# Two gather slots hold the weight chunks of the later projection blocks, and the attention bias keeps its own buffer

## The chip, the cores and the metric

The kernel runs on one core of one Trainium2 chip. The metric is the device time of one execution in microseconds (us); lower is better. The kernel before takes 3186.58 us, the median of 3 runs (3182.06 to 3189.6).

## What is computed

One layer of a decoder step for 1024 prompt tokens and 32 sample tokens: RMSNorm, one input projection (22 chunks of 128 columns), sliding-window attention with a relative-position bias beside a gated linear recurrence (HGRN2), an output projection, and then PEER, a mixture of 16384 one-row experts of which each token picks 8 x 16.

```python
xn = rmsnorm(x, norm_mix_w)
q_a, k_a, v_a, q_h, f_h, i_h, g_h = split(xn @ w_in)
attn = softmax_with_sink(q_a @ k_a.T * scale + rel_bias(dist, table)) @ v_a
h = x + concat(attn, hgrn2(q_h, f_h, i_h, g_h)) @ w_o
hn = rmsnorm(h, norm_ffn_w)
sv, si = top_k(hn @ w_q @ sub_keys, 16)            # two halves per head
fv, fi = top_k(sv[0][:, None] + sv[1][None, :], 16) # per head
act = gelu(einsum('thkd,td->thk', u[eidx], hn))
y = h + einsum('thk,thkd->td', softmax(fv) * act, v[eidx])
```

## The kernel before

The tokens are worked in nine tiles: eight of 128 prompt tokens and one of 32 sample tokens. The kernel runs in periods. In period p three tiles are in work at once: the experts of tile p (called g in the code), the closing norm of tile p - 1 (w), and the front of tile p + 1 and partly p + 2 (f), which is the attention, the recurrence, the output projection and the choice of experts. A period has 128 steps, one for each pick of expert. "Tile 0" below means the stretch in which the rows of tile 0's experts are gathered.

**One pick.** `gather_u` and `gather_v` (on POOL) each fetch, by an indirect DMA, one row of 1024 floats of `peer_u` or `peer_v` for each of the 128 tokens: 128 rows of 4 KB, 512 KB (0.524 MB) in all, into one slot of a ring in `rows`. VectorE multiplies the u row with the normed token and sums it (`dot`, L1680). ScalarE applies Gelu and the gate (`weigh`) and writes a diagonal matrix. TensorE adds the v row, weighted by it, to the sum in PSUM (`add_row`, L1237), and VectorE does so for the first 256 of the columns (`side`, L1691), three steps after the dot. A u slot is free after its dot (semaphore `dots`), a v slot after both `vsum` (TensorE) and `side_sum` (VectorE).

**The ring.** It has 15 slots. `U_SETS` and `V_SETS` say which slots join the u and the v rotation from which tile on, as the buffers that lie under them become free. Before, tile 0 has 5 u and 6 v slots, tiles 1 to 3 have 6 and 6, and tile 4 onward 8 and 7. `ring_table` gives each gather its slot and the earlier pick that it must wait for. POOL issues in one fixed order: u of pick k, then v of pick k - 2 (`V_LAG`). A wait of one gather therefore holds back all that follow it on POOL.

**The projection.** Tokens 0 to 255 are projected before period -1. The rest is done in 44 later blocks (`project_later`, L987): 22 chunks for tokens 256 to 639 and the samples, and 22 for tokens 640 to 1023. `BLOCK_AT` puts 6 of them in period -1 and 16, 8, 7 and 7 into periods 0 to 3, among the picks. Each block needs one chunk of `w_in`, 512 KB, in one of two buffers. In period -1 these buffers are `wp`, slots 12 and 13 of the ring. From period 0 on they are `wp_later`, which lies over `bias`, the attention bias of 8 heads (128 x 2048 floats). `keep_later` (ACT) issues the chunk of block b + 2 when block b is done, but not past the end of a period. The first two chunks of a period are issued by ACT at label 19 of the next tile's front, when the scores of both halves have been masked and so the bias has been read (L738).

**The bias.** Since the chunks overwrite it, SP loads it again from DRAM (`load_bias`, L408, 8 DMAs of 128 KB) once the period's last block is done, for tiles 2 to 5, and `mask_scores` (DVE, L1337) waits for that load.

## Time and profile before

| | before |
|---|---|
| median of 3 runs | 3186.58 us (3182.06 to 3189.6) |
| profiled execution | 3190.91 us, span 3188.8 us |
| granted TensorE clock, mean | 0.971 |
| busy: PE, DVE, ACT, POOL | 81%, 75%, 48%, 65% |
| DMA moved in all | 1214.05 MB, 381 GB/s over the span |
| q0 (gathers): packets' time | 89.2% of 16 engines' span |
| gathers | 1056 of u and 1056 of v |

The span is the time from the first to the last instruction in the profiled execution. A busy share is over the whole span; the DMA share in a window is the mean over the 16 DMA engines and can pass 1 slightly, since packets overlap. "Idle before" of an instruction is the time that its engine stood still, and the name behind the arrow is what ended that.

### The profile page before, as it was taken

How to read it: one execution, taken by the hardware profiler on the slowest of the kernel's cores; microseconds unless marked ns; L12 is line 12 of the kernel's file. 1: busy time of each engine (PE TensorE's matmuls, PEld its weight loads, DVE VectorE, ACT ScalarE, POOL GpSimd, SP SyncE). 2: the span in 40 equal slices, each digit the busy share in tenths (PEclk: the TensorE clock that was granted, in tenths of full speed). 3: DMA queues.
4: the chain of work that ended last, by engine and by line, in shares of the span. 5: the costliest groups of instructions: out<-in, count | busy, mean ns of one | idle time of the engine just before them, and what ended most of it. 6: DMA issues, size and time to landing. Idle time of an engine off the chain costs nothing. (4 is left out here: it accounts for less than half of the span.)

```text
span 3188.8 us, 34779 instructions
## 1 busy us (share of the span) xinstructions
PE 2593.6 (81%) x8357; PEld 1380.7 (43%) x8357; DVE 2397.5 (75%) x5775; ACT 1524.5 (48%) x4133; POOL 2069.0 (65%) x2162
## 2 busy tenths in 40 slices
PE   7997899878977988688967887678767885778967
PEld 6853545445444544354434433343334432443321
DVE  2457777777887877887778878896888778776684
ACT  3415642366346643574346643573348433543333
POOL 1106575666766676667766777767776776676765
PEclk9999999999999999999998999999989999999989
DMA  8519999999999999999999999999999999999998
GB/s 289 196 46 350 361 409 381 412 404 410 400 403 395 410 409 409 388 410 409 407 382 390 401 409 409 394 392 409 409 399 386 405 408 409 367 408 410 409 393 341
DMA packets 360948, 1214.05 MB, mean 381 GB/s; under 512 B 43867, under 2 KB 70460, under 8 KB 359452
## 3 DMA queue, kind: packets, MB, share of 16 engines
q0 software_dynamic: 308288, 1121.46, 89.2%
q1 hardware_dynamic: 24588, 57.77, 4.8%
q10 hardware_dynamic: 27872, 32.61, 2.9%
q8 instruction: 70, 1.15, 0.1%
q14 instruction: 130, 1.06, 0.1%
HBM read 1191.24 MB, written 21.46 MB: 380 GB/s over the span
## 5 line engine op out<-in xcount | busy, mean ns | idle before, releaser
L1237 PE MATMUL ps<-rows,diag 128*128 128x256 f32 (+2 forms) x4224 | 1634.5, 518 | 515.8 <-DMA rows<-in_peer_v,idx 369.3
L1680 DVE CUSTOM_DVE_ANT_0 rows<-rows,ps 128x1024 f32<-128x1024 f32 x1056 | 1281.9, 1214 | 440.2 <-DMA rows<-in_peer_u,idx 437.6
L592 POOL DMA_INDIRECT rows<-in_peer_v,idx x1056 | 1022.3, 968 | 524.1 <-issue 241.0
L576 POOL DMA_INDIRECT rows<-in_peer_u,idx x1056 | 1021.6, 967 | 478.6 <-issue 245.9
L1237 PEld LDWEIGHTS ps<-rows,diag 128*128 128x128 f32 (+1 forms) x4224 | 752.4, 193 | 1269.2 <-issue 816.5
L869 ACT ACTIVATE act_g<-act_g 128x1 f32<-128x1 f32 x1056 | 211.9, 201 | 1196.1 <-DVE act_g L1680 1178.5
L1691 DVE SCALAR_TENSOR_TENSOR resid<-rows,act_g,resid 128x256 f32<-128x256 f32 x1024 | 493.4, 482 | 6.2 <-ACT diag L877 6.2
L877 ACT ACTIVATE diag<-ident,act_g 128x128 f32<-128x128 f32 x1024 | 411.3, 402 | 104.3 <-PE ps L1237 72.5
L873 ACT ACTIVATE act_g<-act_g,gate 128x1 f32<-128x1 f32 x1056 | 311.0, 294 | 34.3
L1116 PE MATMUL ps<-w_sc,r 128*128 128x512 f32 (+1 forms) x576 | 284.4, 593 | 0.9 <-DVE w_sc L1332 0.9
L987 PE MATMUL ps<-rows,bias 128*128 128x384 f32 (+1 forms) x608 | 211.2, 501 | 0.0
L1116 PEld LDWEIGHTS ps<-w_sc,r 128*128 128x128 f32 (+1 forms) x576 | 102.3, 181 | 145.3 <-issue 145.3
L987 PEld LDWEIGHTS ps<-rows,bias 128*128 128x128 f32 x608 | 115.9, 192 | 91.5 <-issue 50.7
L869 ACT ACT_TABLE_LOAD x118 | 151.4, 1283 | 3.1 <-ACT rows L675 1.0
L1099 PE MATMUL ps<-w_o,r 128*128 128x512 f32 (+1 forms) x288 | 142.9, 594 | 0.0
L1064 PE MATMUL ps<-r 128*128 128x128 f32 x512 | 71.9, 284 | 34.4 <-DVE r L1367 34.4
L1064 PEld LDWEIGHTS ps<-r 128*128 128x128 f32 x512 | 65.2, 194 | 70.2 <-DVE r L1367 58.8
L1680 DVE DVE_READ_ACCUMULATOR2_ANT act_g<- 128x1 f32 x1056 | 85.6, 81 | 0.0
L1099 PEld LDWEIGHTS ps<-w_o,r 128*128 128x128 f32 (+1 forms) x288 | 50.5, 181 | 71.4 <-issue 71.4
L1558 DVE MAX8 r<-r 128x8 f32<-128x128 f32 (+1 forms) x198 | 46.3, 275 | 42.3 <-ACT r L783 39.3
L750 ACT ACT_TABLE_LOAD x51 | 65.4, 1283 | 3.7 <-ACT staged L675 2.8
L1420 DVE COPY_PREDICATED a_t<-level_masks,ps 128x512 f32<-128x512 uint8 x64 | 46.2, 722 | 18.9 <-PE ps L1064 18.7
(291 smaller groups left out, 1886.3 us busy)
## 6 DMA issues: line engine op xcount, KB each, us to landing
bias<-in_w_in ACTq DMA_DIRECT2D x38, 512.0 KB, 6.8
rows<-in_peer_u,idx POOLq DMA_INDIRECT x1056, 9.4
rows<-in_peer_v,idx POOLq DMA_INDIRECT x1056, 9.4
r<-proj SPq DMA_DIRECT2D x7, 1344.0 KB, 8.8
w_sc<-in_w_q_t SPq DMA_DIRECT2D x8, 1024.0 KB, 8.5
proj<-staged ACTq DMA_DIRECT2D x41, 192.0 KB, 9.3
rows<-in_w_in POOLq DMA_DIRECT2D x14, 512.0 KB, 3.9
w_o<-in_w_in POOLq DMA_DIRECT2D x10, 512.0 KB, 6.3
```

The lines of the kernel that those rows point to most:

```text
L576: nc.gpsimd.indirect_dma_start(ring[:, slot, :], None, a["peer_u"], bass.IndirectOffsetOnAxis(ap=idx[g % 2][:, k:k + 1], axis=0), engine_s ...
L592: nc.gpsimd.indirect_dma_start(ring[:, slot, :], None, a["peer_v"], bass.IndirectOffsetOnAxis(ap=idx[g % 2][:, k:k + 1], axis=0), engine_s ...
L869: own.mark(nc.scalar.activation(col, col, ACT.Gelu))
L873: own.mark(nc.scalar.activation(col, col, ACT.Copy, scale=gate[g % 2][:, k:k + 1]))
L877: nc.scalar.activation(diag[:, n % DIAGS, 0:m], fold if is_sample(g) else ident[:, :], ACT.Copy, scale=col).then_inc(S["diag_ready"], 1)
L987: last = nc.tensor.matmul((Y[j] if p == -1 else F[2 + j])[:, 0:n], (wp if p == -1 else wp_later)[j][:, d, :], xn[:, d, :], start=(d == 0), ...
L1064: last = nc.tensor.matmul(F[l % 2][:, P * h:P * (h + 1)], lhs[:, h, :], rhs[:, h, :], start=True, stop=True)
L1099: last = nc.tensor.matmul(F[2 + j][0:n, :], mix_t[:, c, 0:n], w_o[:, c, 512 * j:512 * (j + 1)], start=(c == 0), stop=(c == DC - 1))
L1116: last = nc.tensor.matmul(out, hn_t[:, d, 0:n], w_sc[:, 4 * g:4 * g + 4, P * d:P * (d + 1)], start=(d == 0), stop=(d == DC - 1))
L1237: last = nc.tensor.matmul(Y[j][0:m, lo:512], diag[:, n % DIAGS, 0:m], ring[:, slot, 512 * j + lo:512 * (j + 1)], start=(k == 0), stop=(k = ...
L1680: V.tensor_tensor_reduce(ring[:, slot, :], ring[:, slot, :], hn_u, 1.0, 0.0, ALU.mult, ALU.add, col).then_inc(S["dots"], 1)
L1691: V.scalar_tensor_tensor(y, ring[:, slot, 0:SIDE], act_g[:, n % ACTS:n % ACTS + 1], y, ALU.mult, ALU.add)\
```

## The change

The two chunk buffers stay in slots 12 and 13 until the last of the 44 blocks. `wp_later` is gone, the bias is never overwritten before the sample tile, and it is loaded once. The slots 12 and 13 join the rotations only at tile 4: tile 0 then has 4 u and 5 v slots, tiles 1 to 3 have 5 and 5, and tile 4 onward 8 and 7 as before. `keep_later` issues the chunk of block b + 2 across the ends of periods too.

```diff
-U_SETS = {0: (0, 1, 2, 3, 12), 1: (8,), 4: (9, 10)}
-V_SETS = {0: (4, 5, 6, 7, 14, 13), 4: (11,)}
+U_SETS = {0: (0, 1, 2, 3), 1: (8,), 4: (9, 10, 12)}
+V_SETS = {0: (4, 5, 6, 7, 14), 4: (11, 13)}
...
-        wp_later = [bias[:, n * D:(n + 1) * D].rearrange("p (c n) -> p c n", c=DC) for n in range(2)]
...
-                if f >= 2 and f - 2 in BLOCK_AT:
-                    sp.wait_ge(S["block"], blocks_before(f - 1, 0))
-                    load_bias()
...
             def gather_u(g, k):
                 slot, earlier, use = U_SLOTS[PICKS * g + k]
-                if use == 1 and slot in (12, 13):
-                    pool.wait_ge(S["block"], len(BLOCK_AT[-1]))
...
             def keep_later(p, b):
-                if b + 2 < blocks_before(p + 1, 0):
-                    act.dma_start((wp if p == -1 else wp_later)[j], a["w_in"][(b + 2) % CHUNKS]).then_inc(S[f"w_b{j}"], 16)
+                if b + 2 < LATER:
+                    act.dma_start(wp[j], a["w_in"][(b + 2) % CHUNKS]).then_inc(S[f"w_b{j}"], 16)
...
                             exps(f, kv, P if first else 0)
-                            if kv and f and f - 1 in BLOCK_AT:
-                                b0 = blocks_before(f - 1, 0)
-                                for b in (b0, b0 + 1):
-                                    act.dma_start(wp_later[b % 2], a["w_in"][b % CHUNKS]).then_inc(S[f"w_b{b % 2}"], 16)
...
             def mask_scores(f, kv, lo):
-                if f == 0 or f - 2 in BLOCK_AT:
-                    dve.wait_ge(S["bias_in"], 16 * HEADS * max(f, 1))
+                if f == 0:
+                    dve.wait_ge(S["bias_in"], 16 * HEADS)
```

`gather_v` loses the same two lines as `gather_u`, and the matmul of `project_later` reads `wp[j]` in every period.

On POOL, at the start of tile 0's gathers, where the rotations are filled for the first time. Before (L576 is a u gather, L592 a v gather; `dots`, `vsum` and `side_sum` are the semaphores that free a slot):

```order
50 L576 DMA rows<-in_peer_u,idx 128x1024 x2
51 L592 DMA rows<-in_peer_v,idx 128x1024
52 L576 DMA rows<-in_peer_u,idx 128x1024
53 L592 DMA rows<-in_peer_v,idx 128x1024
54 L576 DMA rows<-in_peer_u,idx 128x1024 [waits block]
55 L592 DMA rows<-in_peer_v,idx 128x1024
56 L576 DMA rows<-in_peer_u,idx 128x1024 [waits dots]
57 L592 DMA rows<-in_peer_v,idx 128x1024 [waits proj_out_odd]
58 L576 DMA rows<-in_peer_u,idx 128x1024 [waits dots]
59 L592 DMA rows<-in_peer_v,idx 128x1024
60 L576 DMA rows<-in_peer_u,idx 128x1024 [waits dots]
61 L592 DMA rows<-in_peer_v,idx 128x1024 [waits block]
62 L576 DMA rows<-in_peer_u,idx 128x1024 [waits dots]
63 L592 DMA rows<-in_peer_v,idx 128x1024 [waits side_sum,vsum]
```

And with the change (L570 is the u gather, L584 the v gather):

```order
50 L570 DMA rows<-in_peer_u,idx 128x1024 x2
51 L584 DMA rows<-in_peer_v,idx 128x1024
52 L570 DMA rows<-in_peer_u,idx 128x1024
53 L584 DMA rows<-in_peer_v,idx 128x1024
54 L570 DMA rows<-in_peer_u,idx 128x1024 [waits dots]
55 L584 DMA rows<-in_peer_v,idx 128x1024
56 L570 DMA rows<-in_peer_u,idx 128x1024 [waits dots]
57 L584 DMA rows<-in_peer_v,idx 128x1024 [waits proj_out_odd]
58 L570 DMA rows<-in_peer_u,idx 128x1024 [waits dots]
59 L584 DMA rows<-in_peer_v,idx 128x1024
60 L570 DMA rows<-in_peer_u,idx 128x1024 [waits dots]
61 L584 DMA rows<-in_peer_v,idx 128x1024 [waits side_sum,vsum]
```

The order of the gathers is the same. The first u gather that waits for a dot, and the first v gather that waits for its slot's sums, each stand one gather of their kind earlier (rows 54 and 61 where it was 56 and 63).

On SP, from the load of tile 1's tokens to the closing norm of tile 0. Before:

```order
40 L545 DMA resid<-in_x_prompt 128x1024
41 L468 DMA r<-proj 128x2688
42 L470 DMA k_t<-proj 128x128
43 L408 DMA bias<-skewed 128x256 x8
44 L533 DMA rows<-xn_dram 128x3072
45 L453 DMA r<-in_norm_final 128x1024
46 L455 DMA out_y_prompt<-resid 128x1024
```

And with the change:

```order
40 L541 DMA resid<-in_x_prompt 128x1024
41 L467 DMA r<-proj 128x2688
42 L469 DMA k_t<-proj 128x128
43 L529 DMA rows<-xn_dram 128x3072
44 L452 DMA r<-in_norm_final 128x1024
45 L454 DMA out_y_prompt<-resid 128x1024
```

The eight loads of the bias (L408) are gone, here and at the three later places, and the load of the parked tokens (L533, now L529) follows directly.

## Rows read from the trace of the kernel before

**Rows 1.** Windows, one per tile of gathers (tiles 0 to 4): busy times, PEclk, DMA share, GB/s.

```profile
248.80:621.20 372.40, 328.74 (x1035) 181.25 (x1035) 277.63 (x669) 180.85 (x501) 247.48 (x256) 0.99 1.00 389
621.20:989.10 367.90, 299.32 (x966) 165.40 (x966) 286.94 (x690) 191.78 (x505) 246.70 (x256) 0.98 1.02 405
989.10:1347.00 357.90, 296.56 (x919) 158.11 (x917) 285.11 (x686) 178.88 (x480) 246.94 (x256) 0.97 1.02 401
1347.00:1706.60 359.60, 294.84 (x909) 155.78 (x910) 284.96 (x685) 181.64 (x490) 248.90 (x257) 0.97 1.02 401
1706.60:2046.10 339.50, 267.89 (x807) 134.66 (x805) 280.76 (x677) 174.50 (x469) 250.01 (x256) 0.96 1.02 404
```

**Rows 2.** Groups of instructions by line, shapes kept apart: the dot and the two gathers.

```profile
L1680 DVE CUSTOM_DVE_ANT_0 rows<-rows,ps 128x1024 f32<-128x1024 f32 x1056 | 1281.9, 1214 | 440.2 <-DMA rows<-in_peer_u,idx 437.6
...
L592 POOL DMA_INDIRECT rows<-in_peer_v,idx x1056 | 1022.3, 968 | 524.1 <-issue 241.0 <-DVE resid L1691 163.0 <-PE ps L1237 120.0
L576 POOL DMA_INDIRECT rows<-in_peer_u,idx x1056 | 1021.6, 967 | 478.6 <-issue 245.9 <-DVE idx L1543 127.1 <-DVE act_g L1680 76.8
```

**Rows 3.** The line of the u gathers, L576: issue to landing.

```profile
DMA to landing us min/median/max: 4.2/9.4/18.8
```

**Rows 4.** Timeline of POOL in tile 0: start, duration, line, and the idle time before it.

```profile
300.40 0.94 POOL L576 DMA_INDIRECT rows<-in_peer_u,idx  x1 [3.59 <-DVE act_g L1680]
...
333.60 0.94 POOL L576 DMA_INDIRECT rows<-in_peer_u,idx  x1 [3.25 <-DVE act_g L1680]
...
364.46 0.94 POOL L592 DMA_INDIRECT rows<-in_peer_v,idx  x1 [0.30 <-issue]
371.32 0.94 POOL L576 DMA_INDIRECT rows<-in_peer_u,idx  x1 [5.92 <-DVE act_g L1680]
...
512.36 0.95 POOL L592 DMA_INDIRECT rows<-in_peer_v,idx  x1 [5.73 <-PE ps L1237]
...
520.08 0.94 POOL L576 DMA_INDIRECT rows<-in_peer_u,idx  x1 [1.80 <-DVE act_g L1680]
```

**Rows 5.** Timeline of DVE in tile 0, the work ahead of the dot at 369.83 us.

```profile
369.15 0.43 DVE L1366 TENSOR_TENSOR r<-r 128x256 f32<-128x256 f32 x1 [3.69 <-ACT r L750]
```

**Rows 6.** Windows of some us at three stops, in tiles 0, 2 and 3.

```profile
370.00:374.00 4.00, 4.00 (x17) 2.68 (x18) 4.00 (x8) 2.80 (x10) 2.07 (x3) 1.00 0.55 150
...
1004.00:1006.00 2.00, 0.00 (x0) 0.00 (x0) 2.00 (x5) 1.99 (x6) 0.01 (x1) 1.00 0.55 178
1604.00:1611.00 7.00, 5.40 (x17) 2.69 (x15) 6.92 (x24) 2.51 (x9) 3.06 (x4) 1.00 0.71 214
```

**Rows 7.** Waits of POOL in tile 0: total us, times, longest.

```profile
POOL rows L576 <- DVE act_g L1680: 33.4, 26, 5.9
```

**Rows 8.** Waits of POOL in tile 1.

```profile
POOL rows L592 <- DVE resid L1691: 30.9, 25, 3.6
```

**Rows 9.** Waits of POOL in tile 2.

```profile
POOL rows L592 <- DVE resid L1691: 32.1, 24, 6.0
```

**Rows 10.** Waits of POOL in tile 3.

```profile
POOL rows L592 <- DVE resid L1691: 26.1, 19, 3.2
```

**Rows 11.** Timeline of POOL in tiles 1 and 3: first and last of five stops.

```profile
635.74 0.93 POOL L592 DMA_INDIRECT rows<-in_peer_v,idx  x1 [3.45 <-DVE resid L1691]
...
1568.63 0.94 POOL L592 DMA_INDIRECT rows<-in_peer_v,idx  x1 [3.21 <-DVE resid L1691]
```

**Rows 12.** DMA issues: the bias, KB each, median us to landing.

```profile
bias<-skewed SPq DMA_DIRECT2D x40, 128.0 KB, 11.0
```

**Rows 13.** Instructions on the tile bias: DMA issues, duration ns min/median/max, first and last start.

```profile
L408 SPq DMA_DIRECT2D bias<-skewed x40: 320/432/852, 51.7 to 1625.0; - x40
...
L738 ACTq DMA_DIRECT2D bias<-in_w_in x8: 339/402/1201, 311.6 to 1361.1; - x8
```

**Rows 14.** The line of the later chunk issues, L666, those of period -1.

```profile
L666 ACTq DMA_DIRECT2D rows<-in_w_in x4: 339/346/382, 224.0 to 240.8; - x4
```

**Rows 15.** Timeline of SP: the first of the four reloads.

```profile
637.89 3.75 SPq L408 DMA_DIRECT2D bias<-skewed  x8
```

More of the change, by code:

```diff
@@ L583, in gather_v @@
                 slot, earlier, use = V_SLOTS[PICKS * g + k]
-                if use == 1 and slot in (12, 13):
-                    pool.wait_ge(S["block"], len(BLOCK_AT[-1]))
                 if use == 1 and slot == 7:
@@ L986, in project_later @@
                 for d in range(DC):
-                    last = nc.tensor.matmul((Y[j] if p == -1 else F[2 + j])[:, 0:n], (wp if p == -1 else wp_later)[j][:, d, :], xn[:, d, :],
+                    last = nc.tensor.matmul((Y[j] if p == -1 else F[2 + j])[:, 0:n], wp[j][:, d, :], xn[:, d, :],
                                             start=(d == 0), stop=(d == DC - 1))
```

## The prediction
> **What bounds the kernel now.** I read the windows by tile first, then the groups by line, then the places where POOL stands still. The windows [rows 1] show what the gathers live on: in tiles 0 to 4 the DMA engines are busy all the time (share 1.00 to 1.02) at 389 to 405 GB/s, while PE is busy for 329 of 372 us in tile 0, DVE for 278 and POOL for 247. The DMA engines set the pace, and a pick costs what 2 x 0.524 MB cost at that rate: 1.29 us for a gather at 405 GB/s, 2.59 us for a pick, and more where other transfers come in between. POOL is close behind. A gather keeps it for 0.97 us [rows 2] and 0.30 us pass before the next [rows 4], so 2.54 us for a pick. POOL can therefore refill an emptied DMA queue by only 0.05 us a pick, plus what the other transfers hold the DMA engines up. The dot waits for its row for 437.6 us in all [rows 2], which says the same from the consumer's side: DVE is mostly the one that waits.
>
> The second thing to see is where this breaks. POOL stops when no slot is free, and in tile 0 it stopped for 5.92 us before the gather at 371.32 us [rows 4], because the dot that frees the slot came late. DVE had stood for 3.69 us at 369.15 us waiting for an exponential of the recurrence on ACT [rows 5], with the dot queued behind it. In that stop the rows already asked for ran out, and from 370 to 374 us the DMA engines moved 150 GB/s in place of 405 [rows 6], which is 4 x (1 - 150/405) = 2.5 us of DMA time that does not come back. The ring depth is thus the cover for late dots.
>
> **The change, part by part.**
>
> *The reloads go.* L408 issues 40 loads of 128 KB [rows 12, 13]. Eight of them are the first load, early in the program; the other 32 are four reloads of 1.05 MB, the first at 637.89 us [rows 15], all in tiles 1 to 3, where the DMA engines are full [rows 1]. At 405 GB/s each takes 2.59 us away from the gathers: 4 x 2.59 = 10.4 us off the path. Their wait on SP goes too; the load behind it moves 3.75 us ahead [rows 15], and I cost that at nothing, since it is for a block 28 picks later, over 70 us. DVE's wait for the reload goes as well; I cost it at nothing, for DVE mostly waits for rows.
>
> *Two chunk loads move.* The first two chunks of a period were issued from L738, first at 311.6 us [rows 13], amid tile 0's gathers. They now follow blocks 4 and 5 of period -1. The four issues there stand between 224.0 and 240.8 us [rows 14], 5.6 us apart, so these fall at about 246 and 252 us, one before the gathers begin at 248.8 us [rows 1] and one after. One chunk leaves the full stretch: 0.524 MB, 1.3 us. In the later periods the same two loads move from one full stretch to another, which costs nothing and gains nothing. PE gets each chunk no later than before.
>
> *The bounds of this gain* are 0, where the freed time falls on stretches that late dots limit anyway, and 11.7 us, all of it. I take 11.7 us, since the DMA share is full in every tile.
>
> *The ring gets shallower.* What counts is how many gathers POOL has out beyond the row that the next dot waits for. A u slot is free after its dot, a v slot after the side sum that runs behind the dot three picks later. In tile 0, when the dot of pick k is done, POOL could issue up to u of k + 5 and v of k + 3: nine gathers behind u of k + 1. Now it is u of k + 4 and v of k + 2: seven. In tiles 1 to 3 it was ten and becomes eight. Two gathers of cover are gone everywhere, 2 x 1.29 = 2.59 us. In steady flow that costs nothing: the shortest time from issue to landing is 4.2 us [rows 3], in which the DMA engines finish 3.3 gathers, and seven are more. Where dots come late, the stretch starts with 2.59 us less asked for, and if it empties the queue, that time is lost once; in one stretch of late dots it cannot be lost twice, because the lead is the same at every stop until DVE has caught up.
>
> The trace of before has no operation for this, so it is bounded. Below: 0 for every stretch. Above: 2.59 us for each stretch in which POOL stopped for a slot. In tile 0 I count four stretches: about 300 us, 333 to 371, up to 512 and at 520 us [rows 4], with POOL waiting 33.4 us for dots in all [rows 7]. The queue is shortest there, so I take the full price: 4 x 2.59 = 10.4 us. In tiles 2 and 3 the queue already ran dry once each, at 1004 and from 1604 us, at 178 and 214 GB/s [rows 6]; full price, 2 x 2.59 = 5.2 us. POOL's timeline has five further stops of over 3 us in tiles 1 to 3, the first ending at 635.74 us and the last at 1568.63 us [rows 11]; shorter waits of the same kind make up 30.9, 32.1 and 26.1 us by tile [rows 8 to 10]. At these five the rate did not visibly drop, so the queue held out by an unknown margin, and I take half, 5 x 1.3 = 6.5 us, with 0 and 13 us as ends. Sum of the loss: 22.1 us, between 0 and 28.5 us.
>
> By the shortest landing in the trace, 3.3 gathers in flight are enough [rows 3], and all the losses are then questions of late dots. The Trainium skill, "DMA: Bandwidth & Descriptors", section "Anatomy of one DMA", has a gather of this size done sooner: a fixed 2.0 us and the bytes at 436 GB/s, an estimate of 3.2 us here. By it alone seven gathers are ample, the loss is nil and the sum would be -11.7 us. The trace's 4.2 us is longer, and its stop at 371 us shows a nine-deep lead emptied, so the rows decide.
>
> *The sum.* -11.7 + 22.1 = +10.4 us. The profiled execution took 3190.9 us (span 3188.8 us), so 3201.3 us for one like it; it lies 4.3 us above the median of the runs. On the median, 3186.6 + 10.4 = **3197 us**. A change of under 0.2%, 6.4 us, could not be told from none.
>
> **The rivals.**
>
> *Depth is ample, the bytes decide: faster.* If late dots cost no more than before, only the 11.7 us are left: 3175 us. The place is tiles 1 to 3, where the reloads stood; it decides if the queue still holds two gathers' worth at the ends of most stops. For it: tile 4, with 8 and 7 slots, moves 404 GB/s against 405 in tile 1 with 6 and 6 [rows 1], so more depth bought nothing there. Against it: tile 0, one u slot poorer, is at 389. The rule quoted above points here.
>
> *The two cancel: no change.* If only the stops at which the DMA rate is seen to fall cost their 2.59 us (371, 512, 1004 and 1604 us), the loss is 10.4 us, and the time 3186.6 - 11.7 + 10.4 = 3185 us.
>
> *The rotation throttles every pick: much slower.* Tile 0, with 5 u slots, runs at 389 GB/s and tile 1, with 6, at 405 [rows 1]. If that 4% is the price of one slot, tiles 1 to 3 fall to 389 (15.1 + 11.0 + 11.1 us) and tile 0 by 4% more (15.3 us): 52.5 - 11.7 = +40.8 us, 3227 us. For it: POOL refills by so little a pick that a lost lead stays lost for a long time. Against it: tile 0 also has 16 blocks where tile 1 has 8, so its PE and its dots are later for another reason (329 against 299 us busy).
>
> That the change does not do what it says I leave out: the slots that wait for a dot stand one gather earlier on POOL and the reloads are not there.
>
> **How the numbers follow.** The small loss, as summed, has 0.38; with the five doubtful stops at nothing or in full it reaches from 3190 to 3204 us. Some 0.24 of that lies over 0.2% above before, 0.14 within. Ample depth has 0.18 (0.16 faster, 0.02 within), cancelling 0.20 (0.18 within, 0.02 faster), the throttle 0.24, all slower. That makes 0.18 faster, 0.34 the same, 0.48 slower. The range of 3176 to 3228 us takes in the first three but for part of the ample depth, and the throttle up to its price.
>
> **What would show it.** Tile 0's window should grow from 372 to some 383 us, with a lower GB/s, and POOL's waits for dots there from 33 us to well over 60; the stop near 371 us should empty the queue for about 2.6 us longer. Tiles 1 to 3 together should change by less than 5 us, with some 1 MB less moved in each period that had a reload. Tiles 4 to 8 should keep their times. If tile 0 holds at 372 us, the price of the depth is wrong; if tiles 1 to 3 fall below 395 GB/s, the throttle is right; if tiles 4 on move, something else is at work.

## The result and the profile after

| | before | after |
|---|---|---|
| median of the runs | 3187.22 us (3182.06 to 3192.53, 6 runs) | 3208.43 us (3203.57 to 3214.83, 6 runs) |
| ratio after to before | | 1.0064, 95% interval 1.0051 to 1.0076 |
| profiled execution | 3190.91 us, span 3188.8 us | 3203.57 us, span 3201.8 us |
| granted TensorE clock, mean | 0.971 | 0.964 |

The change makes the kernel slower by 0.64%, which is 20.4 us of 3187 (16.3 to 24.2 us). The forecast was slower by 10.4 us. The two profiled executions lie only 13.0 us apart in span: before was caught above its median and after at the lowest of its six runs. So the traces show where the time went, and the runs say how much it was.

The windows by tile of after, cut as in [rows 1], tiles 0 to 4:

```profile
247.60:630.90 383.30, 334.15 (x1039) 182.18 (x1037) 279.32 (x670) 182.11 (x502) 246.75 (x257) 0.98 1.00 383
630.90:1001.20 370.30, 304.95 (x966) 168.10 (x966) 287.48 (x693) 192.61 (x508) 247.53 (x257) 0.96 1.01 395
1001.20:1361.10 359.90, 295.87 (x917) 156.66 (x917) 284.17 (x683) 179.53 (x483) 246.48 (x256) 0.97 1.01 396
1361.10:1724.30 363.20, 298.70 (x917) 157.98 (x917) 285.71 (x686) 181.18 (x487) 247.42 (x257) 0.96 1.00 391
1724.30:2062.50 338.20, 266.00 (x790) 134.19 (x789) 280.52 (x677) 172.69 (x464) 249.51 (x256) 0.96 1.02 406
```

Against [rows 1] tile 0 is 10.9 us longer, tiles 1 to 3 are 2.4, 2.0 and 3.6 us longer, and tile 4, whose ring is as deep as before, is 1.3 us shorter. The rates fall where the ring is shallower: 383 in place of 389 GB/s, and 395, 396 and 391 in place of 405, 401 and 401. In tile 4 the rate is 406.

Time and rate together split the loss. Length times rate gives the bytes: tiles 0 to 3 moved 581.6 MB before and 577.6 MB after (146.8, 146.3, 142.5 and 142.0), so 4.0 MB less, 9.9 us at 405 GB/s. Yet they took 1476.7 us in place of 1457.8, which is 18.9 us more. The lower rate thus cost 18.9 + 9.9 = 28.8 us in this trace, good to about 1 us, since the rates are whole numbers. By tiles: tile 0 moved 1.9 MB more than before (4.7 us) and lost 6.2 us by its rate; tiles 1 to 3 moved 5.9 MB less (14.6 us) and lost 8.0 + 14.6 = 22.6 us. Of the 1.9 MB in tile 0, 1.1 are gathers (132.98 MB in its window in place of 131.86): with fewer rows in the queue, fewer of tile 0's are still to come when tile 1's begin. The rest is ACT's traffic, with 17 chunk loads in place of 16, since those of period 1 now fall into it. Tiles 4 to 7, with the ring as before, are 4.8 us shorter in this trace than in that of before, for which no cause in the change is known: so far can two single traces differ.

The groups by line of after, the dot and the v gather, as in [rows 2]:

```profile
L1668 DVE CUSTOM_DVE_ANT_0 rows<-rows,ps 128x1024 f32<-128x1024 f32 x1056 | 1283.0, 1215 | 460.4 <-DMA rows<-in_peer_u,idx 458.0
...
L584 POOL DMA_INDIRECT rows<-in_peer_v,idx x1056 | 1021.3, 967 | 542.9 <-issue 240.4
```

The instructions cost what they cost before. The dots stood 458.0 us waiting for rows in place of 437.6, and POOL stood 542.9 us ahead of v gathers in place of 524.1, in a span that grew by 13.0 us. The time is in waits, at both ends of the gathers.

The DMA issues of after, the bias and the later chunks, as in [rows 12]:

```profile
rows<-in_w_in ACTq DMA_DIRECT2D x42, 512.0 KB, 6.7
...
bias<-skewed SPq DMA_DIRECT2D x8, 128.0 KB, 4.4
```

Eight loads of the bias are left of 40, and all 42 later chunks that ACT asks for go to the ring's slots. The reloads are gone, as planned.

**Where in the tiles.** Windows of some us in after, at a stop of tile 0, at the boundary of tiles 0 and 1 (two windows), in tile 2 and in tile 3, as in [rows 6]:

```profile
366.00:372.00 6.00, 5.33 (x21) 3.42 (x22) 6.00 (x13) 3.71 (x10) 3.06 (x4) 1.00 0.87 294
637.00:640.00 3.00, 3.00 (x6) 1.79 (x7) 0.00 (x0) 0.00 (x0) 1.87 (x2) 0.50 1.02 408
645.00:652.00 7.00, 2.93 (x5) 1.72 (x6) 7.00 (x15) 3.27 (x12) 4.69 (x6) 0.65 0.75 246
1013.00:1017.00 4.00, 0.68 (x2) 0.59 (x3) 4.00 (x9) 3.97 (x11) 3.05 (x4) 0.85 0.67 221
1618.00:1632.00 14.00, 8.07 (x23) 3.59 (x21) 13.76 (x49) 4.40 (x16) 8.52 (x9) 1.00 0.77 247
```

The stop at 371 us of before, where 150 GB/s were left over 4 us, has become milder. The boundary of tiles 0 and 1 is a new dry place: the same stretch of before ran full.

The same boundary in before, one window:

```profile
636.00:652.00 16.00, 9.69 (x29) 5.43 (x29) 9.91 (x21) 8.24 (x25) 12.04 (x14) 0.89 1.03 399
```

How it comes about is a chain that can be read off three engines. Timeline of PE in after at this boundary (start, duration, line; in brackets the idle time before it); L1225 adds a v row and L1237 spreads the norm's weights for the next tile:

```profile
631.15 1.53 PE L1225 MATMUL ps<-rows,diag 128*128 128x256 f32 x4 [1.03 <-DMA rows<-in_peer_v,idx]
636.95 2.90 PE L1225 MATMUL ps<-rows,diag 128*128 128x256 f32 x4 [4.27 <-DMA rows<-in_peer_v,idx]
639.64 2.28 PE L1237 MATMUL ps<-ident,small 128*128 128x128 f32 x16
```

Timeline of DVE, the scaling of the next tile's tokens, which every dot of that tile needs:

```profile
642.06 1.29 DVE L1733 SCALAR_TENSOR_TENSOR ps<-resid,small,ps 128x1024 f32<-128x1024 f32 x1 [6.91 <-PE ps L1237]
```

Timeline of POOL, the gathers before and after the stop:

```profile
638.32 0.93 POOL L570 DMA_INDIRECT rows<-in_peer_u,idx  x1 [0.30 <-issue]
645.78 0.94 POOL L584 DMA_INDIRECT rows<-in_peer_v,idx  x1 [6.52 <-DVE resid L1679]
```

A v row that lands late holds PE for 4.27 us. After that idle time PE is granted half its clock (0.50 from 637 to 640 us, which is 1.2 GHz; 0.99 in the 5 us ahead), and the same four matmuls take 2.90 us in place of 1.53. Behind them stands the spread, and DVE stands still for 6.91 us until that is done. With no dots no side sums run, so the v gather gets its slot 6.52 us late, and in that time the rows already asked for run out: 246 GB/s from 645 to 652 us. Before, POOL's stop at this place was 3.45 us [rows 11], and the queue held out.

Adding up over stretches of 0.25 us from 250 to 1750 us the part by which the DMA engines were not busy, in runs of stretches with a share below 0.9 (each packet spread over its own time), gives 12.7 us for the trace of before and 23.7 us for that of after. Before lost more than 0.25 us at 9 places, after at 22. So it is many small new dry places, and no deepening of the old ones in sum. Three of the new ones lie at stops of before that did not run dry there: at 300 us, at this boundary, and at 691 us, where POOL had stopped at 684 us. These 11.0 us are less than half of the 28.8; the rest is a lower rate in stretches that the share does not show as dry. The loss is not spread evenly: in windows of 10 us from 260 us to the end of tile 3, the median rate is 409 GB/s before and 408 after, and 114 of 144 windows run at 403 GB/s or more before, 99 of 146 after.

The waits of POOL in tile 0 of after (total us, times, longest), as in [rows 7]:

```profile
POOL rows L570 <- DVE act_g L1668: 35.0, 33, 5.2
POOL rows L584 <- PE ps L1225: 33.1, 24, 5.7
...
POOL rows L584 <- DVE resid L1679: 8.1, 16, 1.8
```

The waits of POOL in tile 0 of before, for the v gathers:

```profile
POOL rows L592 <- PE ps L1237: 28.5, 25, 5.7
...
POOL rows L592 <- DVE resid L1691: 2.7, 7, 0.8
```

In this trace the u gathers waited hardly longer for dots (35.0 us, where it was 33.4). The v gathers waited 10.0 us longer: 33.1 + 8.1 in place of 28.5 + 2.7. In the traces of four runs below with the same ring in tile 0 (e1, e5, e10, e11) both rose: the dots' waits to 47.9, 44.8, 44.0 and 38.3 us, the v gathers' to between 35.3 and 40.7 us.

### The profile page after: what moved, and what is told of

Its sections match the earlier page's. It is cut to its first block and busy times, and to the rows that moved or that the text cites. A ratio compares the mean times of both kernels' runs of the same rounds, so it can differ in the third digit from the quotient of the medians.

```text
span 3201.8 us, 34734 instructions
## 1 busy us (share of the span) xinstructions
PE 2611.0 (82%) x8357; PEld 1387.0 (43%) x8357; DVE 2399.2 (75%) x5775; ACT 1524.6 (48%) x4133; POOL 2065.7 (65%) x2162
## 5 line engine op out<-in xcount | busy, mean ns | idle before, releaser
L1225 PE MATMUL ps<-rows,diag 128*128 128x256 f32 (+2 forms) x4224 | 1649.5, 522 | 516.9 <-DMA rows<-in_peer_v,idx 373.2
L1668 DVE CUSTOM_DVE_ANT_0 rows<-rows,ps 128x1024 f32<-128x1024 f32 x1056 | 1283.0, 1215 | 460.4 <-DMA rows<-in_peer_u,idx 458.0
L584 POOL DMA_INDIRECT rows<-in_peer_v,idx x1056 | 1021.3, 967 | 542.9 <-issue 240.4
L570 POOL DMA_INDIRECT rows<-in_peer_u,idx x1056 | 1019.4, 965 | 476.9 <-issue 251.7
L1225 PEld LDWEIGHTS ps<-rows,diag 128*128 128x128 f32 (+1 forms) x4224 | 756.1, 194 | 1278.3 <-issue 846.8
L865 ACT ACTIVATE diag<-ident,act_g 128x128 f32<-128x128 f32 x1024 | 411.2, 402 | 104.4 <-PE ps L1225 72.8
L975 PE MATMUL ps<-rows 128*128 128x416 f32 (+1 forms) x704 | 245.6, 504 | 0.0
L975 PEld LDWEIGHTS ps<-rows 128*128 128x128 f32 x704 | 135.0, 193 | 107.6 <-issue 67.7
```

The lines of the kernel that those rows point to most:

```text
L570: nc.gpsimd.indirect_dma_start(ring[:, slot, :], None, a["peer_u"], bass.IndirectOffsetOnAxis(ap=idx[g % 2][:, k:k + 1], axis=0), engine_s ...
L584: nc.gpsimd.indirect_dma_start(ring[:, slot, :], None, a["peer_v"], bass.IndirectOffsetOnAxis(ap=idx[g % 2][:, k:k + 1], axis=0), engine_s ...
L865: nc.scalar.activation(diag[:, n % DIAGS, 0:m], fold if is_sample(g) else ident[:, :], ACT.Copy, scale=col).then_inc(S["diag_ready"], 1)
L975: last = nc.tensor.matmul((Y[j] if p == -1 else F[2 + j])[:, 0:n], wp[j][:, d, :], xn[:, d, :], start=(d == 0), stop=(d == DC - 1))
L1225: last = nc.tensor.matmul(Y[j][0:m, lo:512], diag[:, n % DIAGS, 0:m], ring[:, slot, 512 * j + lo:512 * (j + 1)], start=(k == 0), stop=(k = ...
L1668: V.tensor_tensor_reduce(ring[:, slot, :], ring[:, slot, :], hn_u, 1.0, 0.0, ALU.mult, ALU.add, col).then_inc(S["dots"], 1)
```

## Experiments

All were timed in turn with runs of the kernel before; the us are the ratio's excess over 1 times 3187.

| run | what it is | ratio (95%) | us |
|---|---|---|---|
| the change | | 1.0064 (1.0051 to 1.0076) | +20.4 |
| e1_depth_only | before, shallow ring, reloads kept | 1.0078 (1.0065 to 1.0091) | +24.9 |
| e2_no_reload | before, no reloads | 0.9968 (0.9956 to 0.9981) | -10.2 |
| e3_u_only | before, u rotation one shorter | 1.0028 (1.0017 to 1.0038) | +8.9 |
| e4_v_only | before, v rotation one shorter | 1.0059 (1.0046 to 1.0072) | +18.8 |
| e5_tile0_only | before, both one shorter in tile 0 alone | 1.0032 (1.0020 to 1.0045) | +10.2 |
| e6_after_side2 | the change, side sum one step earlier | 1.0008 (0.9999 to 1.0017) | +2.5 |
| e7_before_side2_later | before, side sum one step earlier from tile 1 on | 0.9974 (0.9963 to 0.9985) | -8.3 |
| e9_shallower | before, two u and two v slots fewer | 1.0318 (1.0301 to 1.0336) | +101 |
| e10_depth_no_reload | e1 and e2 together | 1.0057 (1.0043 to 1.0071) | +18.2 |
| e11_after_reload | the change with the reloads put back | 1.0089 (1.0074 to 1.0105) | +28.4 |
| e12_after_side2_later | the change with the edit of e7 | 1.0008 (0.9999 to 1.0016) | +2.5 |
| e13_lent | slots 12 and 13 lent to the chunks only in tiles 1 to 3 | 0.9993 (0.9983 to 1.0002) | -2.2 |

An interval is about 4 us to either side, so a difference between two of the changed kernels is known to some 5 or 6 us.

### The two halves of the sum

**e1_depth_only**: the rotations of the change in the kernel before. The bias is still overwritten and reloaded.

```diff
-U_SETS = {0: (0, 1, 2, 3, 12), 1: (8,), 4: (9, 10)}
-V_SETS = {0: (4, 5, 6, 7, 14, 13), 4: (11,)}
+U_SETS = {0: (0, 1, 2, 3), 1: (8,), 4: (9, 10, 12)}
+V_SETS = {0: (4, 5, 6, 7, 14), 4: (11, 13)}
```

> The kernel before, with the shallower rotations of the change alone (slots 12 and 13 idle until tile 4); chunks still lie over the bias and the reloads stay. Theory (the ring is the cover for late dots, and the reloads cost DMA time): about 33 us over before, the 21 us measured for the whole change plus 11.7 us that the missing reloads and the moved chunk had given back, so some 3220 us. Rival (the reloads are hidden): 21 us over before, 3208 us, like the change. Rival (the slots cost nothing, the moved chunk loads or their place in the ring do): 3187 us, as before.

Measured: +24.9 us (20.7 to 29.0). The ring alone costs as much as the whole change or more: the 4.5 us between them are within the uncertainty, and 33 us is outside it. So the reloads' gain does not stand out in this run; the next run and e10 and e11 look for it.

**e2_no_reload**: the kernel before without the four reloads; DVE waits for the period's last block where it waited for the reload.

```diff
-                if f >= 2 and f - 2 in BLOCK_AT:
-                    sp.wait_ge(S["block"], blocks_before(f - 1, 0))
-                    load_bias()
...
-                if f == 0 or f - 2 in BLOCK_AT:
-                    dve.wait_ge(S["bias_in"], 16 * HEADS * max(f, 1))
+                if f == 0:
+                    dve.wait_ge(S["bias_in"], 16 * HEADS)
+                elif f >= 2 and f - 2 in BLOCK_AT:
+                    dve.wait_ge(S["block"], blocks_before(f - 1, 0))
```

> The kernel before without the four reloads of the bias: the scores of tiles 2 to 5 are masked with what the chunks left in the buffer, so attention and all behind it are wrong for them; the wait for the reload becomes one for the blocks. Theory: the reloads' 4 x 2.59 us of DMA time come back, 3177 us. Rival (they are hidden behind late dots): 3187 us, within 0.2% of before.

Measured: -10.2 us (6.1 to 14.0 gained), for four reloads of 1.05 MB: 2.55 us each (1.5 to 3.5). On the ring of before the reload costs its bytes, as it was priced. With the scores masked by what the chunks left, tiles 2 to 5 may pick other experts than before; that fetching other rows takes the same time is not shown. e11 below, which keeps the bias right, has 8.0 us for the reloads on the shallow ring.

### Which rotation

**e3_u_only** takes the first line of e1's diff alone, **e4_v_only** the second.

```diff
-U_SETS = {0: (0, 1, 2, 3, 12), 1: (8,), 4: (9, 10)}
+U_SETS = {0: (0, 1, 2, 3), 1: (8,), 4: (9, 10, 12)}
```

> The kernel before with the shallower u rotation alone (4 u slots in tile 0, 5 in tiles 1 to 3; v as before, slot 12 idle until tile 4). Theory of the lead, counted in POOL's order: tile 0 falls from 9 to 7 gathers, the whole of the change, tiles 1 to 3 from 10 to 9, half of it; tile 0 by its trace should lose as in the change, tiles 1 to 3 half, and the time is about 3187 + 20 = 3207 us. Rival (each slot costs its own, wherever it is): half of the depth's 33 us, 3203 us, in tile 0 half of the change's loss.

> The kernel before with the shallower v rotation alone (5 v slots in tiles 0 to 3; u as before, slot 13 idle until tile 4). Theory of the lead: tile 0 falls from 9 to 8, half of the change, tiles 1 to 3 from 10 to 8, all of it; about 3187 + 25 = 3212 us, and more in tiles 1 to 3 than with the u rotation alone. Rival (each slot costs its own): 3203 us, the same by tile as with the u rotation. Rival (only u slots count, since the dots wait for u rows): 3187 us.

Measured: +8.9 us (5.4 to 12.1) for the u slot and +18.8 us (14.7 to 22.9) for the v slot. Together they make 27.7 us, e1 24.9: the two prices add up within the uncertainty. A lead counted in POOL's order cannot say this, since there the tighter rotation decides for both. What was expected of the u slot, +20 or +16 us, was too high either way; for the v slot the rival's +16 is nearest. By the windows of their traces the u slot costs 5.1 us in tile 0 and 0.9 us in tiles 1 to 3, the v slot 8.4 and 14.0 us, but the trace of e3 is the fastest of its ten runs.

POOL's waits over the whole run of e3_u_only:

```profile
POOL rows L576 <- DVE act_g L1680: 206.2, 247, 7.0
POOL rows L592 <- DVE resid L1691: 95.7, 126, 3.9
POOL rows L592 <- PE ps L1237: 79.0, 140, 5.7
```

And of e4_v_only:

```profile
POOL rows L592 <- DVE resid L1691: 202.1, 185, 5.6
POOL rows L592 <- PE ps L1237: 144.8, 161, 5.9
...
POOL rows L576 <- DVE act_g L1680: 42.1, 138, 0.3
```

The shorter rotation takes over the waits. In e3 they are for dots (206.2 us; 76.8 in before [rows 2]), in e4 for the side sum and PE's sum (346.9 us; 283.0 in before [rows 2]). In e4 no wait for a dot is longer than 0.3 us: with the v rotation one shorter, the u rotation never decides alone.

### Does the reload keep its worth on the shallow ring?

**e10_depth_no_reload** joins the edits of e1 and e2. **e11_after_reload** is the change with SP's reload and DVE's wait for it put back:

```diff
+                if f >= 2 and f - 2 in BLOCK_AT:
+                    sp.wait_ge(S["block"], blocks_before(f - 1, 0))
+                    load_bias()
...
-                if f == 0:
-                    dve.wait_ge(S["bias_in"], 16 * HEADS)
+                if f == 0 or f - 2 in BLOCK_AT:
+                    dve.wait_ge(S["bias_in"], 16 * HEADS * max(f, 1))
```

> Both single edits at once on the kernel before: the shallower rotations, and no reloads (so attention is wrong from tile 2 on). It has the ring and the DMA bytes of the change, but the chunks still lie over the bias and the first two of a period are still issued from label 19. Theory A (the reloads' DMA time is worth less where the ring is shallow, since the queue runs dry anyway): as the change, about 20 us over before, 3209 us. Theory B (the reloads are worth their 10 us with either ring, and it is the moved chunk loads or the wait that costs 5 us in the change): 25 - 10 = 15 us over before, 3204 us.

> The changed kernel with the four reloads put back, with their waits (they write the values that are there already). Theory A (worth less with the shallow ring): about 4 us over the change, 3213 us, the same as the depth alone. Theory B: 10 us over the change, 3219 us.

Measured: e10 +18.2 us, which is 6.7 less than e1; e11 +28.4 us, which is 8.0 more than the change. So by these numbers the reloads are worth 7 to 8 us on the shallow ring, where they are worth 10.2 on the deep one. That lies between what the two theories expected (e10 at 20 or 15 us, e11 at 4 or 10 us over the change) and does not decide between them. The same four numbers can be read the other way: without reloads the ring costs 18.2 + 10.2 = 28.4 us, with them 24.9, and 28.4 is what the windows of after gave (28.8). The two halves of the change would then eat some 3 us of each other. Both pairs point that way, but neither is clear of its uncertainty. What is left of the change once ring and reload are taken out, the moved chunk loads and the free issue across periods, stands in two pairs: the change against e10 (+2.2 us) and e11 against e1 (+3.5 us). Both are small, and neither is the gain of 1.3 us that was taken.

### Is the price paid in tile 0?

**e5_tile0_only**: before, with slots 12 and 13 joining at tile 1.

```diff
-U_SETS = {0: (0, 1, 2, 3, 12), 1: (8,), 4: (9, 10)}
-V_SETS = {0: (4, 5, 6, 7, 14, 13), 4: (11,)}
+U_SETS = {0: (0, 1, 2, 3), 1: (8, 12), 4: (9, 10)}
+V_SETS = {0: (4, 5, 6, 7, 14), 1: (13,), 4: (11,)}
```

> The kernel before with the shallower rotations in tile 0 alone: slots 12 and 13 join at tile 1, which then has 6 and 6 as before. Theory: tile 0's part of the loss alone, 10 us, so 3199 us, and tiles 1 to 3 as before. Rival (a lead lost in tile 0 is lost for the following tiles too): nearer to 25 us, 3214 us.

Measured: +10.2 us (6.4 to 14.3). Tile 0 alone costs what the prediction gave it, and the other 14.7 us of e1's 24.9 are left for tiles 1 to 3. The split by tile is good to a few us: in the trace of e5 tile 0 is 12.3 us longer, and tile 1, with the ring of before, is 3.3 us shorter.

### Is the price fixed or does it grow?

**e9_shallower**: two slots fewer in each rotation from tile 0 to tile 3.

```diff
-U_SETS = {0: (0, 1, 2, 3, 12), 1: (8,), 4: (9, 10)}
-V_SETS = {0: (4, 5, 6, 7, 14, 13), 4: (11,)}
+U_SETS = {0: (0, 1, 2), 1: (8,), 4: (9, 10, 12, 3)}
+V_SETS = {0: (5, 6, 7, 14), 4: (11, 13, 4)}
```

> The kernel before with two more slots taken out of the rotations than in e1: 3 u and 4 v slots in tile 0, 4 and 4 in tiles 1 to 3 (8 and 7 from tile 4). Theory (a price for each late stretch, the same for every two gathers of lead): twice the 25 us of e1, 50 us over before, 3238 us. Rival (once the lead is no longer than the way from issue to landing plus the dot, every pick waits): over 100 us, above 3290 us, with a lower rate throughout tiles 0 to 3.

Measured: +101 us (96 to 107). The first two slots cost 24.9 us, the next two 76. The windows by tile of e9_shallower, tiles 0 to 3:

```profile
247.10:655.20 408.10, 345.46 (x1043) 186.79 (x1041) 281.54 (x673) 184.08 (x505) 241.93 (x256) 0.96 0.97 362
655.20:1050.10 394.90, 309.36 (x967) 168.70 (x966) 289.55 (x695) 193.81 (x508) 245.19 (x256) 0.95 0.98 372
1050.10:1427.90 377.80, 296.69 (x917) 155.78 (x917) 285.32 (x683) 181.08 (x484) 246.56 (x257) 0.98 0.99 381
1427.90:1811.30 383.40, 298.38 (x917) 158.38 (x917) 284.85 (x683) 181.05 (x484) 247.18 (x257) 0.97 0.99 374
```

Against [rows 1] every one of the four tiles loses: 35.7, 27.0, 19.9 and 23.8 us. PE, DVE and POOL are busy for much the same time as before (PE 17 us more in tile 0, the rest within some 10 us); the DMA share falls from 1.00 to 1.02 down to 0.97 to 0.99 and the rate by 5 to 8%. The time is what the rival expected here, but its reason, that every pick waits, is not borne out, and neither is the prediction's third rival, a throttle at every pick: of the 10 us windows, 49 of 155 still run at 403 GB/s or more, and POOL stopped for over 1 us ahead of 139 of the 1024 gathers of these tiles, where it was 77 in before. There are more late stretches, and they cost more.

### What holds a v slot

**e6_after_side2** takes the side sum of the change from three steps behind the dot to two:

```diff
-SIDE, SIDE_LAG = 2 * P, 3
+SIDE, SIDE_LAG = 2 * P, 2
```

> The changed kernel with the side sum two steps behind the dot in place of three, so that a v slot is free one dot earlier. Theory of the lead, in POOL's order: in tiles 1 to 3 one gather more (9 for 8), in tile 0 none (the u rotation of 4 binds, 7), if the v slot waits for VectorE's side sum: some 5 us less than the change, 3203 us. Rival (v slots are held by TensorE's sum, not by the side sum): as the change, 3208 us, and dots later where the diagonal is not ready: above it.

Measured: +2.5 us against before, 18 us less than the change, over three times what was expected. POOL's waits over the whole run for the two sums of a v slot, in e6_after_side2:

```profile
POOL rows L584 <- PE ps L1225: 172.8, 221, 5.7
POOL rows L584 <- DVE resid L1679: 95.1, 136, 5.2
```

And in the change:

```profile
POOL rows L584 <- DVE resid L1679: 168.0, 168, 6.5
POOL rows L584 <- PE ps L1225: 130.5, 141, 5.7
```

A step less of holding a v slot gives back nearly all that the change had lost, though not all that the two slots cost (24.9 to 28.4 us). The waits for the side sum fall by 72.9 us and those for TensorE's sum rise by 42.3 us, so the latter now holds more of the slots. It was not free in tile 0. DVE's waits there in e6_after_side2 (total us, times, longest), where ACT writes the diagonals L865:

```profile
DVE resid L1679 <- ACT diag L865: 20.1, 10, 6.7
```

The side sum now comes up before its weight is ready, up to 6.7 us too early, and the next dot stands behind it. From its first dot to its last, tile 0 takes 389.8 us here and 381.5 us in the change, while tiles 1 to 3, each from the last dot of the tile ahead to its own last, are 7.7, 2.5 and 5.4 us shorter, and tile 7, where the ring has 8 and 7 slots in both, 4.3 us.

**e12_after_side2_later** and **e7_before_side2_later** therefore keep three steps in tile 0 and take two from tile 1 on, the one in the change, the other in the kernel before. The two sums also change places in the order, which matters in the one step of tile 1 in which both run:

```diff
+def side_lag(tile):
+
+    return 2 if tile else 3
...
-                    if g is not None and not is_sample(g) and k >= SIDE_LAG:
-                        side(g, k - SIDE_LAG)
-                    if w is not None and not is_sample(w) and k < SIDE_LAG:
-                        side(w, PICKS + k - SIDE_LAG)
+                    if w is not None and not is_sample(w) and k < side_lag(w):
+                        side(w, PICKS + k - side_lag(w))
+                    if g is not None and not is_sample(g) and k >= side_lag(g):
+                        side(g, k - side_lag(g))
```

> The changed kernel with the side sum two steps behind the dot from tile 1 on and three in tile 0. From the traces of the change and of e6: tile 0 as in the change, 8 us better than e6, tiles 1 on as in e6: 3191 - 8 = 3183 us, below the kernel before. Rival (e6's tiles 1 to 3 were fast because tile 0 was slow and had asked for less): 3191 us or more.

> The kernel before with the side sum two steps behind the dot from tile 1 on. Theory (v slots are held by the side sum, so this is one gather more lead with any ring; the deep ring needs it less): some 6 us below before, 3182 us. Rival (it helps a shallow ring only): as before, 3188 us. Rival (dots wait for the diagonal): above.

Measured: e12 +2.5 us, the same as e6. By the same count tile 0 is 5.1 us shorter than in e6, but tiles 1 and 2 are 4.8 us longer, so the expected gain did not come. The rival on record, that e6's later tiles were short because its tile 0 was long, has the time right (3191 us or more); why tile 1 gives the gain back was not tried. e7 -8.3 us (4.8 to 11.8 gained): 3181.66 us, faster than both kernels. The same step gains 8.3 us with the deep ring and 17.9 with the shallow one (20.4 - 2.5, by e6 and by e12). In all their traces tile 7, whose ring the change does not touch, is some 4 us shorter; what that comes from was not tried. In e7's trace tiles 1 to 3 together are only 2.1 us shorter. So about 4 us of the 8.3 and 14 of the 17.9 can be the ring's cover in tiles 1 to 3, which fits a cover that is dearer the thinner it is.

### A version with both

**e13_lent**: slots 12 and 13 are in the rotations in tile 0, hold the chunks in tiles 1 to 3, and come back at tile 4, so that one reload is left of four; the side sum as in e7. `LAST_12` and `LAST_13` are the last picks of tile 0 in the two slots.

```diff
+U_SETS = {0: (0, 1, 2, 3, 12), 1: (8,), 4: (9, 10, 12)}
+V_SETS = {0: (4, 5, 6, 7, 14, 13), 4: (11, 13)}
+LENT = {1: (12, 13)}
...
-            order = list(sets.get(n // PICKS, ())) + order
+            order = list(sets.get(n // PICKS, ())) + [s for s in order if s not in LENT.get(n // PICKS, ())]
...
-                if b + 2 < blocks_before(p + 1, 0):
+                if b + 2 < (blocks_before(p + 1, 0) if p < 1 else LATER):
...
+                                if f == 2:
+                                    act.wait_ge(S["dots"], LAST_12 + 1)
+                                    act.wait_ge(S["vsum"], LAST_13 + 1)
+                                    act.wait_ge(S["side_sum"], LAST_13 + 1)
```

> Slots 12 and 13 in the rotations in tile 0, lent to the chunks in tiles 1 to 3 and back from tile 4; in period 0 the chunks lie over the bias, which is loaded again once, not four times; side sum two steps behind the dot from tile 1 on. From the traces: tile 0 as before (10 us less than the change), one reload of 2.6 us, tiles 1 on as in e6: about 3183 - 10 + 3 = 3176 us, below both kernels. Rival (the loss of the change is in tiles 1 to 3 as much): 3188 us.

Measured: -2.2 us (5.4 gained to 0.6 lost), so not told from before, where a clear gain was expected; the rival, that the loss of the change is in tiles 1 to 3 as much, expected this. Against e7 it is 6.1 us slower, about the uncertainty: three reloads less, at 2.55 us each, did not pay for two slots less in tiles 1 to 3 even with the shorter hold. e7 remains the best version.

## Why the prediction was right and wrong

**Right: the direction, the two terms and the range.** The cover of the ring is the larger term and the reloads are the smaller: +24.9 us (e1) against -10.2 us (e2). The time lies in the range and on the side that had the largest chance. Tile 0's window was to grow to some 383 us, and is 383.3, though 4.7 us of that are bytes that moved into it. Tile 4's time and rate held. That the ring costs time, and the reloads their bytes, is shown; where the ring's time is paid was right in part, as said below.

**The reloads: right on the ring of before, perhaps too large beside the new one.** 4 x 2.59 = 10.4 us was taken in full, "since the DMA share is full in every tile". That was read from the profile of before, and e2 confirms it there with 10.2 us. In the kernel after, tiles 1 to 3 run at 391 to 396 GB/s, and e10 and e11 have 7 and 8 us, which is not clear of 10.4. The prediction had named the reason itself, as its lower bound: freed time that falls on stretches which late dots limit is worth nothing. Two terms of one sum were each priced as if the other were not there.

**The moved chunk loads: sign not borne out.** -1.3 us was taken; the two pairs of runs have +2.2 and +3.5 us, within their uncertainty of nothing. The traces show a wait that the prediction did not have. Timeline of POOL, the fourth v gather, in before:

```profile
260.07 0.94 POOL L592 DMA_INDIRECT rows<-in_peer_v,idx  x1 [0.30 <-issue]
```

And in after:

```profile
262.56 0.94 POOL L584 DMA_INDIRECT rows<-in_peer_v,idx  x1 [3.99 <-DMA proj_s<-rows]
```

It waits for a store of the projection out of its slot. ACT now issues the moved chunk load 1.4 us ahead of that store, and the store takes 10.1 us to land in place of 5.4. The stop is there in all four traces with both moved loads (3.99 us here, 5.72 in e11, 5.30 in e6, 5.12 in e12), and in none of the others but for 1.4 us in e13. What it costs in the end was not taken apart.

**The ring: right in tile 0 by its sum, too low in tiles 1 to 3, as far as the runs tell.** The prediction had 10.4 us for tile 0 and 11.7 us for tiles 1 to 3, 22.1 in all. e5 has 10.2 for tile 0, and e1 leaves 14.7 us for the others. That tile 0's sum comes out is luck: it is made of four stops, two of which cost nothing, and leaves out the stretch behind them that cost about half (see the place of the price below). The whole term is 2.8 us short by e1, and without the reloads, as in the change, 6.3 us short (28.4). Of these, 2.8 us is within the uncertainty and 6.3 us at its edge. Its bounds of 0 to 28.5 us just hold it. Tiles 1 to 3 together were to change by less than 5 us; they grew by 8.0 in the trace, and that hides 22.6 us of lost rate behind 14.6 us of bytes that are gone.

**Where the 10 us between 10.4 and 20.4 come from.** The ring is 2.8 us dearer than summed, ring and reloads eat some 3 us of each other, and the chunk loads came out some 3.5 to 5 us worse than taken: together about the difference, as they must be, since the four runs (e1, e10, e11 and the change) make one sum. Each is within the uncertainty of its runs, so no single one is shown to be all of it. The step that most likely failed is the ring's term for tiles 1 to 3: 11.7 us by the prediction, 14.7 us by e1 less e5, and 22.6 us by the windows, which price the missing bytes in full.

**The place of the price: half right.** Full price was to be paid at the stops that were already dry, and half at those that were not. The stop at 371 us did not empty the queue for 2.6 us longer in the trace of after: POOL waited 5.17 us in place of 5.92 in [rows 4].

POOL's timeline in tile 0 of after, at that stop:

```profile
368.02 0.94 POOL L570 DMA_INDIRECT rows<-in_peer_u,idx  x1 [5.17 <-DVE act_g L1668]
```

How late the tile runs is told by its dots. e5 is the run to read, since nothing but tile 0's ring differs in it. Timeline of DVE in before, the dots of picks 36, 52 and 92 (from 0) of tile 0 and the first of tile 1:

```profile
360.77 1.21 DVE L1680 CUSTOM_DVE_ANT_0 rows<-rows,ps 128x1024 f32<-128x1024 f32 x1
...
408.70 1.22 DVE L1680 CUSTOM_DVE_ANT_0 rows<-rows,ps 128x1024 f32<-128x1024 f32 x1 [0.93 <-DMA rows<-in_peer_u,idx]
...
525.98 1.21 DVE L1680 CUSTOM_DVE_ANT_0 rows<-rows,ps 128x1024 f32<-128x1024 f32 x1
...
633.34 1.22 DVE L1680 CUSTOM_DVE_ANT_0 rows<-rows,ps 128x1024 f32<-128x1024 f32 x1 [2.32 <-DMA rows<-in_peer_u,idx]
```

And the same four in e5_tile0_only:

```profile
361.56 1.21 DVE L1680 CUSTOM_DVE_ANT_0 rows<-rows,ps 128x1024 f32<-128x1024 f32 x1
...
413.49 1.22 DVE L1680 CUSTOM_DVE_ANT_0 rows<-rows,ps 128x1024 f32<-128x1024 f32 x1 [0.93 <-DMA rows<-in_peer_u,idx]
...
530.97 1.21 DVE L1680 CUSTOM_DVE_ANT_0 rows<-rows,ps 128x1024 f32<-128x1024 f32 x1
...
643.95 1.22 DVE L1680 CUSTOM_DVE_ANT_0 rows<-rows,ps 128x1024 f32<-128x1024 f32 x1
```

e5 is 0.8 us late ahead of the stop at 371 us, 4.8 us late behind it, still 5.0 us behind the stops at 512 and 520 us, and 10.6 us at the next tile. Counted from each run's own first dot, e1, e5 and e10 are 4.7 to 5.5 us late at pick 52, 5.2 to 6.2 at pick 92 and 10.8 to 11.6 at the next tile. So the stretches up to 371 us cost about their 2 x 2.59 us, the two at 512 and 520 us cost nothing, though the first of these was dry, and the other half is paid behind them, where the sum had no term. In the trace of the change the same count is -0.5, 1.2 and 11.1 us, and in e11, which runs the same program up to there, 3.7, 4.4 and 14.1: one trace is good to some 3 to 4 us. In tiles 1 to 3 the dry places at 1004 and 1604 us did not deepen much, and stretches that had not been dry became so.

**What it is that waits: wrong.** POOL's waits for dots in tile 0 were to go from 33 to well over 60 us. They went to 35.0, and to 38 to 48 us in the four other traces with this ring; the v gathers' waits, for which nothing was forecast, rose by 4 to 10 us. The lead was counted as "u of k + 4 and v of k + 2: seven", one number for both rotations, with a u and a v slot worth the same. e3 and e4 show 8.9 and 18.8 us, and that these add up. Before already shows which rotation is the tighter: POOL waited 283.0 us for v slots and 76.8 us for dots [rows 2]. A v slot is held for longer, and e6 takes one step off that hold and 18 us off the time; that this is the whole reason is argued, not shown.

**The rivals.** Ample depth is refuted by e1. It was also where a rule pointed. The rows here: the shortest landing is 4.3 us in after, but the median is 8.3 us, and a ring that is two gathers shallower costs 24.9 us.

The line of the u gathers of after, as in [rows 3]:

```profile
DMA to landing us min/median/max: 4.3/8.3/16.6
```

By the Trainium skill, "DMA: Bandwidth & Descriptors", section "Anatomy of one DMA", a single gather of this size would take an estimated 3.2 us, and fewer in flight would then do. No row here shows a gather as short, and the count of gathers that one lone transfer needs is not the count that late consumers need.

The cancelling rival falls with the result. The throttle was given a threshold, tiles 1 to 3 below 395 GB/s, and they came out at 395, 396 and 391, so that test did not tell. Its price of 52.5 us for the ring is not borne out by e1. e9 shows that the price of two slots is not fixed: with four gone all four tiles lose, yet a third of the windows still run at the full rate. So it stays a price for late stretches, as the prediction had it, but the number of stretches that run short grows as the ring gets shallower (9, 22 and 52 dry places over 0.25 us in before, after and e9), and the prediction had held that number fixed.

## What to carry to other kernels

A ring that feeds gathers at the memory's pace is priced by taking slots away one at a time and timing it: here the first two cost 25 us and the next two 76, and the stops that were dry in the trace of before did not tell where. A slot is worth more the longer its last consumer holds it, so look at what frees it before giving it away, and try first to free it sooner (here one step was worth 8 to 18 us, some 4 of them in a tile whose ring was not touched). And a gain that is worked out in the profile of before, such as DMA time freed, has to be asked again under the limits that the same change brings.

## What the runs showed that was not expected

The price of depth is paid with the queue seldom visibly dry. In e9 tiles 0 to 3 lose 5 to 8% of their rate, and the DMA share falls by only 3 or 4 hundredths, to between 0.97 and 0.99. A queue with fewer gathers in it counted as nearly as busy and moved less: a packet of the gathers took 153 ns on the mean in these tiles, where it was 147 in before. The GB/s column shows what the share hides.

The time from issue to landing fell as the ring got shallower, with a median of 9.4 us [rows 3], 8.3 us in after and 7.5 us in e9. The shortest landing is 4.1 to 4.3 us in every run, so about half of a landing here is standing in the queue: a shorter median was a sign of a starved queue, and the kernel with the shortest is the slowest.

A reload of 1.05 MB in pieces of 128 KB, whose rows are a quarter as long as the gathers' 4 KB, cost 2.55 us (e2; 1.5 to 3.5), which agrees with the pace of the gathers, 2.59 us at 405 GB/s.
